# Three regrouped spots of a one-core transformer kernel: the first modulated normalisation in two halves, the router's logits with the tokens as weights, and weight splits placed earlier

### Which function is being tuned?

```python
def first_block(x, c, ...):
    c_act = jax.nn.silu(c)
    for layer in range(2):
        mod = c_act @ ada_w[layer] + ada_b[layer]                 # 1024 -> 6 x 1024
        sh1, sc1, g1, sh2, sc2, g2 = [m[:, None, :] for m in jnp.split(mod, 6, axis=-1)]
        h = _rms_norm(x, norm_mix[layer]) * (1.0 + sc1) + sh1
        x = x + g1 * _mixer(h, ..., w_in[layer], ...)             # begins with h @ w_in
        h = _rms_norm(x, norm_ffn[layer]) * (1.0 + sc2) + sh2
        y = _swiglu(h, ...) if layer == 0 else _moe(h, ...)
        x = x + g2 * y

def _moe(h, w_router, w_gate, w_up, w_down):
    logits = (h @ w_router).astype(jnp.float32)                   # 1024 -> 8
    top_val, top_idx = lax.top_k(logits, 2)
    ...

def second_block(x, ...):
    h = rms_norm(x, norm1_g)
    z, xbc, dt_raw, q, k, v, g_ssd, g_attn = jnp.split(h @ w_in, ...)
    ...
```

### What was edited?

At the start, the stream brings the first halves of shift and scale, then the first slot of `inA0`, then the second halves, then the rest. The norm and its transposed blocks 0 to 3, and the first two of the four parts of `inA0`, now run ahead of the second halves; the units 2 and 3 of the modulation stand on TensorE between part 1 and part 2 of `inA0`. In the router, the logits come from `hT` as weights (128x128) with 8 columns moving, twice per block (two halves of the tokens), where before the router's 8 columns were the weights, 256 token columns moved, and the result was copied and turned; the transposes back come in pairs of blocks, and both halves of the broadcast `g3` stand ahead of the matmuls that count the ranks. Ahead of `xbc`, ScalarE makes the high parts of the first two chunks before its squares of `n1`, and VectorE the low parts around the root; before, both stood inside the norm's loop over the blocks.

```diff
--- before.py
+++ after.py
@@ -84,7 +84,7 @@
 
 
 def plan():
-    p = ada(0, 0, 2048)
+    p = ada(0, 0, 512) + ada(0, 1024, 1536)
     for l in range(2):
         into = [panels(f"inA{l}", "w_in", (l,), KT, 768, 1184), panels(f"inD{l}", "w_in", (l,), KT, 0, 512),
                 panels(f"qup{l}", "w_q_up", (l,), 2, 0, 768) + panels(f"kvup{l}", "w_kv_up", (l,), 1, 0, 1024),
@@ -95,6 +95,8 @@
         for n, stage in enumerate(into):
             for at, slot in enumerate(stage):
                 p.append(slot)
+                if (l, n, at) == (0, 0, 0):
+                    p += ada(0, 512, 1024) + ada(0, 1536, 2048)
                 if mod and (n, at) in behind:
                     p.append(mod.pop(0))
         if l == 0:
@@ -531,12 +533,16 @@
     pe_mods(K, pe, 0)
     pe_mods(K, pe, 1)
     pe_mods_turn(K, pe, 0)
-    pe_mods(K, pe, 2)
     pe_mods_turn(K, pe, 1)
     pe_turn(K, pe, "nm0", lambda j, i: K.x[:, i, 128 * j:128 * j + 128], KT, "v")
+    pe_along(K, pe, "nm0")
+    pe_mods(K, pe, 2)
+
+
+def pe_second_half(K, pe):
+
+    pe_mods_turn(K, pe, 2)
     pe_mods(K, pe, 3)
-    pe_mods_turn(K, pe, 2)
-    pe_along(K, pe, "nm0")
     pe_mods_turn(K, pe, 3)
 
 
@@ -578,13 +584,17 @@
     dve_mods(K, v, 1)
     dve_mods_turn(K, v, 0)
     dve_eps(K, v, "nm0")
+    dve_mods_turn(K, v, 1)
     dve_root(K, v, "nm0")
+    v.split_to(1)
+    dve_mod_scale(K, v, 0, 0, "nm0", 0, 4)
+    dve_mod_t(K, v, "nm0", K.sc, shift_of(K, 0, 0), 0, 4)
     dve_mods(K, v, 2)
-    dve_mods_turn(K, v, 1)
     dve_mods(K, v, 3)
     dve_mods_turn(K, v, 2)
-    v.split_to(1)
     dve_mods_turn(K, v, 3)
+    dve_mod_scale(K, v, 0, 0, "nm0", 4, 8)
+    dve_mod_t(K, v, "nm0", K.sc, shift_of(K, 0, 0), 4, 8)
 
 
 def act_squares(K, a, s, p, c0, c1, after):
@@ -717,16 +727,13 @@
         v.tt(lo[:, j, :], turned(K, j), hi[:, j, :].bitcast(F32), ALU.subtract, key=(s, "lo", j), own=False)
 
 
-
-BETWEEN = {"nm0": ("inA0", {2: 2, 4: 3, 6: 4}), "nf0": ("ffng", {4: 3, 6: 4}), "nm1": ("inA1", {4: 3, 6: 4}), "n1": ("xbc", {2: 1, 4: 2, 6: 4}),
-           "n2": ("up2", {4: 3, 6: 4})}
-
-
 def split_between(K, x, s, j):
 
-    stage, parts = BETWEEN.get(s, (None, {}))
-    if j in parts:
-        x.split_to(K.parts[stage][0] + parts[j])
+    stage = {"nm0": "inA0", "nf0": "ffng", "nm1": "inA1", "n1": "xbc", "n2": "up2"}.get(s)
+    if j == 2 and s == "nm0":
+        x.split_to(K.parts[stage][0] + 2)
+    if j in (4, 6) and stage:
+        x.split_to(K.parts[stage][0] + 1 + j // 2)
 
 
 def act_mod_t(K, a, s, shift=None):
@@ -739,8 +746,9 @@
             a.act(K.hT[:, j, :], K.rtmp4[:, j % 4, :], ACT.Identity, bias=shift[:, j:j + 1], key=(s, "hi", j), own=False)
 
 
-def dve_mod_scale(K, v, layer, which, gain):
-    v.stt(K.sc[:, :], K.mod[:, layer, 8 * which + 8:8 * which + 16], 1.0, K.col(gain, 0, 8), ALU.add, ALU.mult)
+def dve_mod_scale(K, v, layer, which, gain, j0=0, j1=KT):
+    at = 8 * which + 8
+    v.stt(K.sc[:, j0:j1], K.mod[:, layer, at + j0:at + j1], 1.0, K.col(gain, j0, j1 - j0), ALU.add, ALU.mult)
     v.last()
 
 
@@ -748,7 +756,7 @@
     return K.mod[:, layer, 8 * which:8 * which + 8]
 
 
-def dve_mod_t(K, v, s, scale, shift=None):
+def dve_mod_t(K, v, s, scale, shift=None, j0=0, j1=KT):
 
     def low(j):
         v.wait_ge(K.act, (s, "hi", j))
@@ -758,16 +766,16 @@
         else:
             v.stt(K.hTl[:, j, :], src, shift[:, j:j + 1], hi, ALU.add, ALU.subtract, key=(s, "lo", j), own=False)
     v.wait_ge(K.act, (s, "along"))
-    for j in range(KT):
+    for j in range(j0, j1):
         v.wait_ge(K.pe, (s, "t", j // 2 * 2))
         if j >= 4:
             v.wait_ge(K.dve, (s, "lo", j - 4))
         v.stt(K.rtmp4[:, j % 4, :], turned(K, j, TURNED.get(s, (4, 5, 6, 7))), scale[:, j:j + 1], K.along, ALU.mult, ALU.mult,
               key=(s, "v", j), own=False)
-        if j:
+        if j > j0:
             low(j - 1)
         split_between(K, v, s, j)
-    low(KT - 1)
+    low(j1 - 1)
 
 
 def pe_rows(K, pe, key, lhs, kt, banks=(0, 1, 2, 3), by=(("dve", 0), ("dve", 1)), block=None, at_part=None):
@@ -900,12 +908,13 @@
 
 
 def dve_mods_turn(K, v, u):
+    at = (0, 8, 4, 12)[u]
     v.wait_ge(K.pe, ("modturn", u))
-    v.tt(K.mod[:, 0, 4 * u:4 * u + 4], K.ps[COLUMN][:, 0:4], K.col("ab0", 4 * u, 4), ALU.add, key=("mods", u))
-
-
-def pe_broadcast(K, pe, s, banks, halves=(0, 1)):
-    for half in halves:
+    v.tt(K.mod[:, 0, at:at + 4], K.ps[COLUMN][:, 0:4], K.col("ab0", at, 4), ALU.add, key=("mods", u))
+
+
+def pe_broadcast(K, pe, s, banks):
+    for half in range(2):
         b = banks[half]
         pe.wait_ge(K.dve, (s, "diag", half))
         pe.take(b)
@@ -1240,7 +1249,8 @@
 
     def values(x):
         pe_values(K, pe, s, x, js[x])
-    pe_rows(K, pe, f"inA{l}", hrows(K), KT, by=COPIES, block=ready(K, pe, f"nm{l}"))
+    pe_rows(K, pe, f"inA{l}", hrows(K), KT, by=COPIES, block=ready(K, pe, f"nm{l}"),
+            at_part=None if l else lambda n: pe_second_half(K, pe) if n == 2 else None)
     pe_rows(K, pe, f"inD{l}", hrows(K), KT, by=COPIES, banks=BANKS_D)
     pe.wait_ge(K.s_rest, 32)
     pe.wait_ge(K.dve, (s, "low", "rows"))
@@ -1733,31 +1743,26 @@
 
 def pe_routing(K, pe):
 
-    def back(j):
-        for part, src in enumerate((K.hT, K.hTl)):
-            for i in range(2):
-                b = BACK[part][i]
-                if j % 4 == 0:
-                    pe.take(b)
-                pe.tr(K.ps[b][:, 128 * (j % 4):128 * (j % 4) + 128], src[:, j, 128 * i:128 * i + 128].bitcast(F32),
-                      done=("back", j // 4, part, i) if j % 4 == 3 else None)
-                if j % 4 == 3:
-                    pe.given(b, (K.act, ("rows", j // 4, part, i)))
     pe.take(0)
     block = ready(K, pe, "nf1")
     for k in range(KT):
         block(k)
         o = slice(8 * k, 8 * k + 8)
-        pe.mm3(K.ps[0][0:8, 0:256], (K.rout[:, 0, o], K.rout[:, 1, o]), (K.hT[:, k, :], K.hTl[:, k, :]), k == 0, k == KT - 1,
-               done="logit rows" if k == KT - 1 else None)
-        if k:
-            back(k - 1)
-    pe.wait_ge(K.act, "logit rows")
-    for i in range(2):
-        pe.tr(K.ps[0][:, 256 + 8 * i:264 + 8 * i], K.modrow[0:8, 0, 128 * i:128 * i + 128], done="logits" if i else None)
+        for i in range(2):
+            pe.mm3(K.ps[0][:, 8 * i:8 * i + 8], hrows(K)(k, i), (K.rout[:, 0, o], K.rout[:, 1, o]), k == 0 and i == 0, k == KT - 1,
+                   done="logits" if k == KT - 1 and i else None)
+        for j in (k - 1, k) if k % 2 else ():
+            for part, src in enumerate((K.hT, K.hTl)):
+                for i in range(2):
+                    b = BACK[part][i]
+                    if j % 4 == 0:
+                        pe.take(b)
+                    pe.tr(K.ps[b][:, 128 * (j % 4):128 * (j % 4) + 128], src[:, j, 128 * i:128 * i + 128].bitcast(F32),
+                          done=("back", j // 4, part, i) if j % 4 == 3 else None)
+                    if j % 4 == 3:
+                        pe.given(b, (K.act, ("rows", j // 4, part, i)))
     pe.given(0, (K.dve, "logits"))
-    back(KT - 1)
-    pe_broadcast(K, pe, "g3", (6, 7), (0,))
+    pe_broadcast(K, pe, "g3", (6, 7))
     pe.take(2)
     pe.wait_ge(K.dve, "sel")
     sel, US, ones = K.sel, K.steps[:, 0:128], K.steps[:, 128:256]
@@ -1767,7 +1772,6 @@
     pe.mm(K.ps[2][:, 16:24], ones, sel[:, 0, :], True, False)
     pe.mm(K.ps[2][:, 16:24], ones, sel[:, 1, :], False, True, done="ranks")
     pe.given(2, (K.dve, "count"))
-    pe_broadcast(K, pe, "g3", (6, 7), (1,))
 
 
 def act_routing(K, a):
@@ -1775,9 +1779,6 @@
     a.act(K.steps[:, 0:128], K.cst("US"), ACT.Copy, own=False)
     a.act(K.steps[:, 128:256], K.cst("ones"), ACT.Copy, key="steps", own=False)
     for half in range(2):
-        if half:
-            a.wait_ge(K.pe, "logit rows")
-            a.act(K.modrow[0:8, 0, 0:256], K.ps[0][0:8, 0:256], ACT.Copy, key="logit rows", own=False)
         for part in range(2):
             for i in range(2):
                 a.wait_ge(K.pe, ("back", half, part, i))
@@ -1797,7 +1798,7 @@
     m1, m2, ix = (K.rt[:, 128 + 2 * q:130 + 2 * q] for q in range(3))
     w1, w2, ex = (K.rt[:, 134 + 2 * q:136 + 2 * q] for q in range(3))
     v.wait_ge(K.pe, "logits")
-    v.copy(lg, K.ps[0][:, 256:272].rearrange("p (i e) -> p i e", i=2), key="logits")
+    v.copy(lg, K.ps[0][:, 0:16].rearrange("p (i e) -> p i e", i=2), key="logits")
     eidx = K.cst("eidx").unsqueeze(1).to_broadcast([128, 2, 8])
 
     def wide(w):
@@ -2077,6 +2078,7 @@
 
     def squares(way):
         by = ("x", 7) if way else ("e", 7)
+        a.split_to(K.parts["xbc"][0] + 2)
         act_squares(K, a, "n1", 0, 0, 512, lambda i: (by, "add", 2 * i))
         act_root_ahead(K, a)
         act_last_squares(K, a, "n1", 512, lambda i: (by, "add", 2 * i + 1))
@@ -2702,10 +2704,7 @@
     for l in range(2):
         if l:
             dve_root(K, v, f"nm{l}")
-        else:
-            dve_mod_scale(K, v, 0, 0, "nm0")
-        dve_mod_t(K, v, f"nm{l}", K.sc, shift_of(K, l, 0))
```

(4 more changed lines are left out.)

### What does the profiler show before the change?

How to read it: one execution, slowest core, us unless ns; L and a number is a source line. 1 busy time by engine, 2 the same in 40 slices (tenths; PEclk the granted TensorE clock), 3 DMA queues, 4 the chain that set the end, 5 groups by cost and what they waited for, 6 DMA issues and landing times. The chain is left out here.

```text
span 2161.6 us, 27979 instructions
## 1 busy us (share of the span) xinstructions
PE 2002.5 (93%) x11071; PEld 1720.6 (80%) x11071; DVE 1670.5 (77%) x2154; ACT 1329.6 (62%) x1969; POOL 0.2 (0%) x4
## 2 busy tenths in 40 slices
PE   7878999987899999999999999979999988889999
PEld 5668778867778888888888887779877878879987
DVE  6867888676679989998998999778655655567873
ACT  3644433366577777787877776657556545536652
POOL 0000000000000000000000000000000000000000
PEclk9977999998899999999999999989999999889999
DMA  8525789741259989998998998655414532224542
GB/s 322 201 76 197 272 301 327 270 142 40 98 200 366 364 343 359 355 367 330 362 363 329 367 368 312 253 196 178 135 41 156 195 117 98 98 98 149 183 169 104
DMA packets 70089, 497.18 MB, mean 230 GB/s; under 512 B 8000, under 2 KB 8256, under 8 KB 10688
## 3 DMA queue, kind: packets, MB, share of 16 engines
q1 hardware_dynamic: 69664, 494.28, 62.2%
q10 hardware_dynamic: 288, 1.05, 0.1%
HBM read 494.25 MB, written 1.05 MB: 229 GB/s over the span
## 5 line engine op out<-in xcount | busy, mean ns | idle before, releaser
L338 DVE TENSOR_TENSOR wlo<-ring,whi 128x1024 fp32r<-128x1024 f32 (+1 forms) x845 | 1016.3, 1216 | 285.5 <-ACT whi L384 267.7
L384 ACT ACTIVATE whi<-ring 128x1024 fp32r<-128x1024 f32 (+1 forms) x845 | 886.5, 1054 | 498.3 <-PE ps L236 453.3
L236 PE MATMUL ps<-whi,hT 128*128 128x256 f32 (+2 forms) x944 | 323.2, 342 | 26.2 <-DVE hTl L292 7.6
L236 PE MATMUL ps<-wlo,hT 128*128 128x256 f32 (+2 forms) x944 | 317.6, 336 | 0.0
L236 PE MATMUL ps<-whi,hTl 128*128 128x256 f32 (+2 forms) x944 | 317.2, 336 | 0.0
L236 PE MATMUL ps<-whi,xg 128*128 128x512 f32 (+1 forms) x768 | 290.6, 378 | 5.4 <-DVE wlo L338 5.2
L236 PE MATMUL ps<-whi,xgl 128*128 128x512 f32 (+1 forms) x768 | 286.7, 373 | 0.0
L236 PE MATMUL ps<-wlo,xg 128*128 128x512 f32 (+1 forms) x768 | 286.4, 373 | 0.0
L236 PEld LDWEIGHTS ps<-whi,hT 128*128 128x128 f32 x944 | 185.7, 197 | 51.8 <-issue 7.6
L236 PE MATMUL ps<-whi,hf 128*128 128x512 f32 x528 | 209.5, 397 | 10.7 <-DVE wlo L338 4.7
L236 PE MATMUL ps<-wlo,hf 128*128 128x512 f32 x528 | 206.8, 392 | 0.0
(11 more groups left out here) (286 smaller groups left out, 2629.6 us busy)
## 6 DMA issues: line engine op xcount, KB each, us to landing
ring<-in_wstream SPq DMA_DIRECT2D x462, 1024.0 KB, 5.1
ring<-in_wstream SPq DMA_DIRECT2D x4, 832.0 KB, 6.7
ring<-in_wstream SPq DMA_DIRECT2D x6, 256.0 KB, 2.5
cst<-in_cst SPq DMA_DIRECT2D x1, 1028.0 KB, 7.3
x<-in_x SPq DMA_DIRECT2D x1, 1024.0 KB, 13.5
work<-in_bias ACTq DMA_DIRECT2D x2, 512.0 KB, 5.6
ring<-in_wstream SPq DMA_DIRECT2D x2, 512.0 KB, 3.9
out_x<-x SPq DMA_DIRECT2D x1, 1024.0 KB, 4.1
```

Source lines behind the costliest of these rows:

```text
L236: i = self.e.matmul(out, lhsT, rhs, start=start, stop=stop, skip_group_check=True)
L338: i = self.e.tensor_tensor(K.wlo[:, q % NS, 0:cols], src, hi.bitcast(F32), ALU.subtract)
L384: i = self.e.activation(K.whi[:, q % NS, 0:cols], K.ring[:, m % RING, at:at + cols], ACT.Copy)
```

### What were the times without the change?

| | kernel before |
|---|---|
| median of 3 runs | 2163.04 us |
| profiled execution: time, span | 2163.43 us, 2161.6 us |
| mean granted TensorE clock | 0.951 |
| TensorE busy | 2002.5 us (93%) |
| TensorE weight loads busy | 1720.6 us (80%) |
| VectorE busy | 1670.5 us (77%) |
| ScalarE busy | 1329.6 us (62%) |
| DMA, mean | 230 GB/s |

### What was predicted before the run?

Most of the span was taken as products at TensorE's pace, untouched by the change, which acts at three joints. Terms +3, +1 and +3 sum to +7, less a little for overlaps: 2169.5 us, range 2162 to 2176.

### Faster or slower?

Change in run time: +0.68%.

The changed kernel took 2174.31 us (median; 2170.61 to 2182.85), beside it the kernel before 2161.72 us. The ratio is 1.0068, with a 95% interval of 1.0051 to 1.0087: slower by about 15 us, while the two medians alone lie 12.6 us apart. Timed a second time it was at 1.0075 (1.0054 to 1.0097).

What follows compares the result with a forecast made beforehand.

Steps and rivals of the forecast that it cites:

- The start, forecast +3 us: Start of the kernel: the second units come later, so the stage ends some 2 to 4 us later, counted as +3.
- the fourth unit of the modulation at about 47 us: Start: the fourth modulation unit would be done at about 47 us instead of 39.25.
- The order it named: Start: VectorE takes up units 2 and 3 after blocks 0 to 3; TensorE runs turn, unit, turn in series.
- a unit at 3.59 us: Start: a modulation unit between two turns on TensorE was counted at 3.59 us.
- about ten microseconds sooner: Start: with halves, the first product, begun at 41.34 us before, can begin about ten microseconds sooner.
- The router, forecast +1 us: Router: a 0.37 us copy and its two turns go, but 24 matmuls become 48; net +1 us.
- five matmuls of 8 columns in 0.72 us: Router: from this rate, 48 matmuls were said to need about 7 us.
- the half level as a possibility: Router: the 48 matmuls would take more than about 7 us where the clock is at the half level.
- the second half of the broadcast ahead of the rank matmuls: Router: the broadcast's second half moves ahead of the ranks; included in the net +1 us.
- The joint ahead of `xbc`, forecast +3 us: Before `xbc`: ready low parts take back most of the norm's delay, but blocks come later than the product wants: +3.
- the 7 us forecast: Before `xbc`: ScalarE waits for the first megabyte, makes two splits, then squares, so the norm starts about 7 us later.
- The other side, 2158 us: Start and `xbc`: early parts hide the second units, low parts save what squares lose: about 2158 us; faster had chance 0.13.

### Why was the prediction right in direction and too small?

The forecast was 2169.5 us, 0.3% slower; measured was a ratio of 1.0068 (1.0051 to 1.0087), a median of 2174.31 us. The median lies in the stated range of 2162 to 2176 us, but the loss is more than twice the one forecast. The step that failed is the size of the terms, the router's above all: +1 us was forecast and about 5 us were measured, because its matmuls were priced at the full clock and ran at the half one. The start's +3 us was too small as well, in part for the same reason.

**Main cause.** The loss is the sum of three separate costs. Put back one at a time in the whole change (1.0075 in that timing), the start was worth 0.0023 (about 5 us of 2162), the router 0.0022 (about 5 us) and the joint ahead of `xbc` 0.0033 (about 7 us). Each of these differences is uncertain by some 0.0027. An estimate that fits a plain sum to all eight timings with one, two or three of the spots changed gives 0.0023 (about 5 us) for each, uncertain by some 0.0010, and so 15 us for the whole; which spot is the dearest is not settled. In the start and the joint TensorE waits for operands that the new order makes later; in the router it is busy, but on slower work and at half the clock.

**The start, forecast +3 us.** The direction was right, the term was mis-sized. The prediction put the fourth unit of the modulation at about 47 us; it was done at 55.0 us, and the next product began at 64.51 instead of 53.12 us. The order it named was the right one (turn, unit, turn in series on TensorE behind the first two parts of the product), but it counted a unit at 3.59 us, its time at the full clock. The unit took 5.78 us, and each of the two turns 3.4 us, where one at the full clock took 2.5: the granted clock was 0.53 between 21 and 32 us and 0.63 between 42 and 65 us, where the kernel before had 1.00 and 0.89. That is about 4 of the 8 us by which the estimate missed; the rest is that the series began only at 41.19 us, after VectorE had taken up unit 2 at 37.70 us, behind blocks 0 to 3, and summed it. With the start alone changed and a granted clock of 0.84 and 0.81 there, the unit was done at 49.9 us. In the six profiles with the changed start the granted clock between 21 and 32 us was 0.53 to 0.84; in the five with the old start it was 1.00 four times and 0.70 once. So the lower clock goes with the new order, but which of its instructions lets it fall is not shown. When TensorE ran the last unit ahead of the turn before it and VectorE copied that earlier unit's row sooner, with no work taken away, the next product began 2.3 us sooner in one execution of each, less than executions of the changed start differ. The first product, said to begin about ten microseconds sooner, began 6.6 us sooner (34.71 against 41.34). Of the 11.4 us by which that next product came later, 7.1 us were left ahead of the router, but no giving back by the change is shown: the stretch between took 539.0 us in the profile before and 534.7 after, and 532.6 to 537.1 in four other kernels with the old start.

**The router, forecast +1 us.** This step failed by size. Its price, five matmuls of 8 columns in 0.72 us, was taken at the full clock, and it was set against the copy and turns saved. In the run the stage from the first matmul of the logits to the rank matmuls took 20.0 us instead of 12.9 (19.9 to 20.0 in all five profiles with the changed router, 12.9 to 13.4 in the five with the old one), with the granted clock at 0.50 throughout, while the kernel before rose to 1.00 after 5 us. The prediction named the half level as a possibility and gave it no price. The cause is shown in the stage: in the changed router alone, with the same weight loads and 256 columns moving instead of 8, the clock rose to 0.96 and 1.00, a load took 192 ns instead of 333 (medians), the logits came after 11.5 us instead of 15.3, and the whole stage took 14.3 us instead of 20.0. So the half clock accounts for 5.7 of the 7.1 us. The other step that the prediction named, the second half of the broadcast ahead of the rank matmuls, is a part of this: at the half clock the ranks began 2.0 us after the selection `sel`, which they need, was done (617.2 to 619.20), and with 256 columns and the full clock they waited for `sel` alone. In the total the gain from the wider matmuls could not be seen (1.0014 against 1.0017). The page "TensorE: Matmul & The Clock Gate" of the Trainium skill (Part 1, "What's actually happening") says that the throttle is released by activity, by how busy TensorE has been recently. The trace bears this out only in part: in the changed router TensorE was recorded busy for 19.8 of 20.0 us and the clock stayed at 0.50; the measurement decides.

**The joint ahead of `xbc`, forecast +3 us.** The mechanism was right as told: ScalarE, which comes to the splits first, stood for 18.63 us until the slot had landed, and its first square came at 1430.67 us, 7.0 us behind the last addition, where the kernel before had taken it at 1405.65, 5.1 us ahead of that addition's end. Against the last addition this is 12.0 us later, not the 7 us forecast. The low parts were ready and saved TensorE its wait for them, as the prediction said, and took back more than it counted on: the first product came 2.4 us later behind the last addition (15.9 us against 13.5) and the first result 3.2 us later. The same page (Part 1, "Architectural detail", on the queue depths) says that ScalarE's queue is strictly first in, first out, while TensorE may pull weight loads ahead; the trace agrees for ScalarE, since the squares of the first half of `x` waited behind the split until 1430.67 although their input was ready at 1419.5. The stage thus shows the 3 us forecast. The cost in time is less certain: 0.0007 (-0.0009 to 0.0023) with the joint alone changed, 0.0033 by removal, 0.0023 in the estimate from all timings. If it is more than the stage's 3.2 us, where the rest arises is open: from the first product of `xbc` to the end the five profiles with the changed joint took 741.4 us on average and the six without 738.4, but each group spreads by 6 to 7 us.

**The other side, 2158 us.** The prediction's other case needed the early product parts to hide the second units wholly, and the early low parts to outweigh the late squares. Neither happened: VectorE waited 6.34 and 3.54 us for TensorE inside the second units, and the joint's first product was late.

### What carries over to other kernels?

A stage that is moved is best priced at the clock it will run at, not at the clock that the old rows show: read the granted clock of the stretch, and ask what TensorE will be doing there. A product written with wide weights and a few moving columns can cost more than one with few weight columns and many moving ones, even where it saves a copy and a turn. And a wait that is put early in an engine's program, here a split ahead of the squares, delays all that stands behind it, by 12.0 us for the squares here, so it pays where its data have landed by then or what it saves is worth more.

### What did the runs show of the hardware?

Moving 32 times as many columns made the same 48 matmuls of the router faster: 11.5 us instead of 15.3 us to the logits, since the granted clock rose from 0.50 to 0.96 and 1.00 in one case and stayed at 0.50 for 20 us in the other, with TensorE busy for 14.2 of 15 us in the one and 19.8 of 20 us in the other. So TensorE can be recorded as busy nearly throughout and still stay at the half level, with 128x128 weight loads, 8 moving columns each, and transposes between them. In the start, the same changed stage ran with a granted clock of 0.53 to 0.84 between 21 and 32 us in different kernels and executions, and the next product began 40.9 us after ScalarE's first square of `x` where it was 0.84, and 45.4 us where it was 0.53 or 0.57.
